# The front of two expert layers: router by column tile, ranks in five products, gathers by halves, weight splits between copies

### What does this kernel compute?

```python
def hierarchical_moe(h, w_router_grp, b_router_grp, w_router_exp, b_router_exp,
                     w_gate, w_up, w_down):
    hf = h.reshape(B * S, D)                                   # 256 x 1024
    grp_prob = jax.nn.softmax((hf @ w_router_grp + b_router_grp).astype(f32), axis=-1)
    grp_w, grp_idx = lax.top_k(grp_prob, 1)
    exp_logits = (hf @ w_router_exp + b_router_exp).astype(f32).reshape(-1, N_GROUPS, EXPERTS_PER_GROUP)
    sel_logits = jnp.take_along_axis(exp_logits, grp_idx[:, :, None], axis=1)[:, 0]
    top_logit, top_idx = lax.top_k(sel_logits, TOP_K_IN_GROUP)
    top_w = jax.nn.softmax(top_logit, axis=-1) * grp_w
    ...
    for g in range(N_GROUPS):
        a = jnp.einsum('nd,edf->nef', hf, w_gate[g])
        u = jnp.einsum('nd,edf->nef', hf, w_up[g])
        y = y + jnp.einsum('nef,efd->nd', jax.nn.silu(a) * u * comb[:, g, :, None], w_down[g])
    return y.reshape(B, S, D)
```

### What was edited?

The router's products go chunk by chunk of `h` for both token halves, with the bias first, and the first half's turns stand between them; the second half's turns follow the rank products, which are five in place of seven. VectorE takes the low part of the first half before the ranks and that of the second after the selection matrices. The gathers of the three small tiles go in four pieces in place of two, the products of one gather are ordered by part and half, and the last piece and the shares are moved behind the first unit's up product. The high and low splits of the first turn's weights stand between the gathers' copies, and those of the second turn stand in units 0 and 1. In the first of the two layers, one part of the preparation of the next layer's modulation is moved behind the second half's turns.

```diff
-RT_PE = {"logits": 1, "tokens": 2, "ranks": 3, "gather": 4, "shares": 8, "selT": 9, "out": 10}
-RT_N = 13
+RT_PE = {"logits": 1, "tokens": 2, "ranks": 3, "tokens_1": 4, "gather": 5, "shares": 11, "selT": 12, "out": 13}
+RT_N = 16
+GA_N = 6
 RT_DVE = {"group": 1, "order": 2, "select": 4, "top": 5, "shares": 6, "cw": 7}
...
                 eng.wait_ge(S["chunk_ok"], KT * (SIDX[s] - 1) + k + 1)
+        def gathered_part(n):
+            if n < 2:
+                return (slice(4 * n, 4 * n + 4), slice(0, T)), PS[:, 2 * n:2 * n + 2, :].rearrange("p a (b c) -> p (a b) c", c=T)
+            b = (4, 0, 2, 4)[n - 2]
+            return (slice(2 * n - 4, 2 * n - 2), slice(T, SLOTS_N)), PS[:, b:b + 2, 0:SLOTS_N - T]
...
             def moe(l):
                 norm(("moe", l), E["sq"], E["rs"], 1)
-                act.wait_ge(S["rt_pe"], RT_N * l + RT_PE["tokens"])
                 for t in range(TT):
+                    act.wait_ge(S["rt_pe"], RT_N * l + RT_PE["tokens_1" if t else "tokens"])
                     A(tok_hi[:, t], PS[:, 2 * t:2 * t + 2, :].rearrange("p a b -> p (a b)"), ACT.Copy).then_inc(S["tok_hi"], 1)
...
                 gathered(0)
                 gathered(1)
-                gathered(2)
-                gathered(3)
                 act.wait_ge(S["rt_dve"], 7 * l + RT_DVE["top"])
                 for t in range(TT):
                     A(E["gx"][:, t], E["lg"][:, t, 0:NG], ACT.Exp, bias=E["sc"][:, t, 0:1], accum_out=E["sc"][:, t, 1:2])
                 A(E["sc"][:, :, 2:3], E["sc"][:, :, 3:4], ACT.Exp).then_inc(S["rt_exp"], 1)
-                for turn in range(2):
-                    for p in range(3):
-                        weights_hi(turn, p)
+                weights_hi(0, 0)
+                gathered(2)
+                weights_hi(0, 1)
+                gathered(3)
+                gathered(4)
+                weights_hi(0, 2)
+                gathered(5)
                 u0 = NU * l
                 for u in range(NU + 3):
...
                         act.wait_ge(S["rt_pe"], RT_N * l + RT_PE["selT"])
                         A(selT[:].rearrange("p a b -> p (a b)"), PS[:, 0:3, :].rearrange("p a b -> p (a b)")[:, 0:TILES * T], ACT.Copy)\
                             .then_inc(S["st_ev"], 1)
+                    if u == 0:
+                        weights_hi(1, 0)
+                        weights_hi(1, 1)
                     if u < NU and MU_LAST[MU[u][0]] == u and MU[u][0] + 2 < NE:
                         weights_hi(MU[u][0] + 2, 0)
                         weights_hi(MU[u][0] + 2, 1)
...
             def moe(l):
                 norm(("moe", l), E["rs"])
-                if l == 0:
-                    ada_mod(1, 0, 2, 5)
                 lg, sc = E["lg"], E["sc"]
                 V.memset(lg[:, :, NG:8], NEG)
                 V.memset(E["cnt"], -1.0)
...
                 V.tensor_tensor(E["oh"], io(NG), E["gf"][:, :, 0:1].to_broadcast([P, TT, NG]), ALU.is_equal).then_inc(S["rt_dve"], 1)
-                for t in range(TT):
+                def token_rest(t):
                     dve.wait_ge(S["tok_hi"], TT * l + t + 1)
                     V.tensor_tensor(tok_lo[:, t], PS[:, 2 * t:2 * t + 2, :].rearrange("p a b -> p (a b)"), tok_hi[:, t].bitcast(F32),
                                     ALU.subtract).then_inc(S["tok_lo"], 1)
+                V.tensor_scalar(E["base"][:, 1], cc("iota")[:, 0:NG], float(P), float(BIG_TILES * P), ALU.mult, ALU.add)
+                token_rest(0)
                 dve.wait_ge(S["rt_pe"], RT_N * l + RT_PE["ranks"])
                 iota, bf, base = cc("iota"), E["bf"], E["base"]
-                V.tensor_copy(E["cnt"][:, 0:NG], PS[:, 6, 272:272 + NG])
...
                 V.tensor_scalar(first[:], E["ordf"], float(EPG), None, ALU.mult).then_inc(S["rt_dve"], 1)
-                dve.drain()
-                V.tensor_scalar(base[:, 1], base[:, 1], float(P), float(BIG_TILES * P), ALU.mult, ALU.add)
+                V.scalar_tensor_tensor(base[:, 1], base[:, 0], -float(P), base[:, 1], ALU.mult, ALU.add)
                 dve.drain()
                 V.scalar_tensor_tensor(base[:, 2], iota[:, 0:NG], bf[:, 0:1], base[:, 1], ALU.not_equal, ALU.mult)
...
                                            ALU.mult, ALU.add)
                 dve.drain()
+                dve.wait_ge(S["rt_pe"], RT_N * l + RT_PE["tokens_1"])
                 for t in range(TT):
                     V.tensor_tensor(sel[:, t], iota.unsqueeze(1).to_broadcast([P, TILES, P]),
                                     E["posm"][:, t].unsqueeze(2).to_broadcast([P, TILES, P]), ALU.is_equal).then_inc(S["rt_dve"], 1)
+                token_rest(1)
+                if l == 0:
+                    ada_mod(1, 0, 2, 5)
...
                         hi, lo = (dn_hi[:, turn % 2, q], dn_lo[:, turn % 2, q]) if p == 2 else \
                             (gu_hi[:, turn % 2, 2 * p + q], gu_lo[:, turn % 2, 2 * p + q])
                         V.tensor_tensor(lo, raw[:, m % MOE_RAW], hi.bitcast(F32), ALU.subtract).then_inc(S["mo_lo"], 1)
-                for turn in range(2):
-                    for p in range(3):
-                        weights_lo(turn, p)
+                gathered(0)
+                gathered(1)
+                weights_lo(0, 0)
+                gathered(2)
+                weights_lo(0, 1)
+                gathered(3)
+                gathered(4)
+                dve.wait_ge(S["rt_exp"], l + 1)
...
+                gathered(5)
                 dve.wait_ge(S["rt_pe"], RT_N * l + RT_PE["shares"])
-                V.tensor_copy(E["cw"], PS[:, 4, 0:TILES * 8].rearrange("p (a b) -> p a b", b=8)).then_inc(S["rt_dve"], 1)
+                V.tensor_copy(E["cw"], PS[:, 7, 0:TILES * 8].rearrange("p (a b) -> p a b", b=8)).then_inc(S["rt_dve"], 1)
                 dve.drain()
                 u0 = NU * l
...
                     if 1 <= u <= NU:
+                        if u == 1:
+                            weights_lo(1, 2)
                         dve.wait_ge(S["hht_hi"], u0 + u)
                         V.tensor_tensor(hht_lo[:, (u - 1) % 2], PS[:, 6 + (u - 1) % 2, 0:FE].rearrange("p (f c) -> p f c", c=P),
                                         hht_hi[:, (u - 1) % 2].bitcast(F32), ALU.subtract).then_inc(S["hht_lo"], 1)
+                    if u == 0:
+                        weights_lo(1, 0)
+                        weights_lo(1, 1)
                     if u < NU and MU_LAST[MU[u][0]] == u and MU[u][0] + 2 < NE:
                         weights_lo(MU[u][0] + 2, 0)
...
-                            pe.wait_ge(S["chunk_ok"], KT * SIDX[s] + k + 1)
-                        mm(PS[:, 6, 64 * t:64 * t + NG + NE], h[:, k, P * t:P * t + P], E["wr"][:, k], start=k == 0, stop=False)
-                    last = mm(PS[:, 6, 64 * t:64 * t + NG + NE], ones[0:1, :], row[:, l, 0:NG + NE], start=False, stop=True)
+                    mm(PS[:, 6, 64 * t:64 * t + NG + NE], ones[0:1, :], row[:, l, 0:NG + NE], start=t == 0, stop=False, skip_group_check=True)
+                def turn_token(t, k):
+                    return nc.tensor.transpose(PS[:, 2 * t + k // 4, P * (k % 4):P * (k % 4) + P], h[:, k, P * t:P * t + P], ident)
+                for k in range(KT):
+                    pe.wait_ge(S["chunk_ok"], KT * SIDX[s] + k + 1)
+                    for t in range(TT):
+                        last = mm(PS[:, 6, 64 * t:64 * t + NG + NE], h[:, k, P * t:P * t + P], E["wr"][:, k], start=False, stop=k == KT - 1,
+                                  skip_group_check=True)
+                    if k < KT - 1:
+                        turn_token(0, k)
                 last.then_inc(S["rt_pe"], 1)
-                for t in range(TT):
-                    for k in range(KT):
-                        last = nc.tensor.transpose(PS[:, 2 * t + k // 4, P * (k % 4):P * (k % 4) + P], h[:, k, P * t:P * t + P], ident)
-                last.then_inc(S["rt_pe"], 1)
+                turn_token(0, KT - 1).then_inc(S["rt_pe"], 1)
                 pe.wait_ge(S["rt_dve"], 7 * l + RT_DVE["group"])
...
-                mm(PS[:, 6, 256:256 + NG], ones, oh[:, 0], start=True, stop=False)
-                mm(PS[:, 6, 256:256 + NG], cc("sufneg"), oh[:, 0], start=False, stop=True)
-                mm(PS[:, 6, 264:264 + NG], ones, oh[:, 0], start=True, stop=False)
-                mm(PS[:, 6, 264:264 + NG], ones, oh[:, 1], start=False, stop=False)
-                mm(PS[:, 6, 264:264 + NG], cc("sufneg"), oh[:, 1], start=False, stop=True)
-                mm(PS[:, 6, 272:272 + NG], ones, oh[:, 0], start=True, stop=False)
-                mm(PS[:, 6, 272:272 + NG], ones, oh[:, 1], start=False, stop=True).then_inc(S["rt_pe"], 1)
-                pe.wait_ge(S["tok_lo"], TT * (l + 1))
-                pe.wait_ge(S["rt_dve"], 7 * l + RT_DVE["select"])
+                both = oh.rearrange("p a b -> p (a b)")
+                mm(PS[:, 6, 256:256 + 2 * NG], ones, both, start=True, stop=False, skip_group_check=True)
```

(128 more changed lines are left out.)

### What does the profiler show before the change?

The page is one execution under the profiler, slowest core; times in us unless marked ns, Lnnn a source line. Parts: engine busy times, 40 slices in busy tenths (PEclk is TensorE's granted clock), DMA queues, the critical chain, the costliest instruction groups (busy, mean ns, idle before and its releaser), DMA issues.

```text
span 3368.8 us, 46436 instructions
## 1 busy us (share of the span) xinstructions
PE 3199.8 (95%) x15800; PEld 2686.9 (80%) x15800; DVE 2241.7 (67%) x4506; ACT 1456.3 (43%) x2135; POOL 162.7 (5%) x297
## 2 busy tenths in 40 slices
PE   6989999998999996999999999999699999999998
PEld 5678887767888786889888888888588988888887
DVE  5557776444677645389866666665548986666666
ACT  2436665333566524113334444443412334444444
POOL 2100000100000000050000000000014000000000
PEclk8979999997999997999999999999799999999999
DMA  8648887643788640342455555544033245555553
GB/s 307 229 148 291 295 296 258 230 153 124 286 297 294 235 158 32 108 140 74 136 192 187 189 187 188 187 162 161 25 119 130 73 157 192 187 188 187 187 187 125
DMA packets 167144, 614.76 MB, mean 182 GB/s; under 512 B 18752, under 2 KB 18784, under 8 KB 166096
## 3 DMA queue, kind: packets, MB, share of 16 engines
q1 hardware_dynamic: 151632, 551.62, 47.7%
q0 software_dynamic: 15360, 61.16, 4.8%
HBM read 611.66 MB, written 1.05 MB: 182 GB/s over the span
## 4 chain that ended last, share of the span: by engine, by line
PE 84%; DVE 10%; ACT 2%; DVEq 2%; DMA 1%; issue 1%; POOL 0%; ACTq 0%; POOLq 0%
PE PS L1505 14%; PE PS L1507 13%; PE PS L1506 13%; PE PS L2012 10%; PE PS L1533 10%; PE PS L2013 5%; PE PS L1994 4%; PE PS L1975 4%; PE PS L1545 2%; DVE arena L1375 1%; DVE arena L1376 1%; DVE arena L1382 1%; PE PS L2003 1%; PE PS L1555 1%; PE PS L1739 1%
## 5 line engine op out<-in xcount | busy, mean ns | idle before, releaser
L2012 PE MATMUL PS<-x_lh,w_hi 128*128 128x512 f32 x1472 | 525.3, 397 | 0.0
L915 DVE TENSOR_TENSOR w_lo<-arena,w_hi 128x1024 fp32r<-128x1024 f32 x440 | 521.0, 1219 | 1.5
L534 ACT ACTIVATE w_hi<-arena 128x1024 fp32r<-128x1024 f32 x440 | 444.0, 1049 | 116.6 <-PE PS L1507 64.5
L2013 PE MATMUL PS<-x_lh,w_lo 128*128 128x256 f32 x1472 | 412.8, 280 | 0.0
L1505 PE MATMUL PS<-w_hi,pw_hi 128*128 128x512 f32 x1024 | 406.1, 397 | 6.7 <-DVE w_lo L915 6.2
L1507 PE MATMUL PS<-w_hi,pw_lo 128*128 128x512 f32 x1024 | 402.4, 393 | 0.0
L1506 PE MATMUL PS<-w_lo,pw_hi 128*128 128x512 f32 x1024 | 400.4, 391 | 0.0
L2012 PEld LDWEIGHTS PS<-x_lh,w_hi 128*128 128x128 f32 x1472 | 276.5, 188 | 66.2
L1146 DVE TENSOR_TENSOR gu_lo<-raw,gu_hi 128x1024 fp32r<-128x1024 f32 x256 | 297.3, 1220 | 30.6 <-ACT gu_hi L625 30.5
L2013 PEld LDWEIGHTS PS<-x_lh,w_lo 128*128 128x128 f32 x1472 | 277.6, 189 | 7.1
L1533 PE MATMUL PS<-x,arena 128*128 128x256 f32 x1152 | 261.9, 388 | 10.9 <-ACT x L691 10.3
(11 more groups left out here) (408 smaller groups left out, 5137.6 us busy)
## 6 DMA issues: line engine op xcount, KB each, us to landing
raw<-in_w_gu SPq DMA_DIRECT2D x256, 512.0 KB, 5.4
arena<-in_u_t SPq DMA_DIRECT2D x256, 512.0 KB, 4.5
arena<-in_v_t SPq DMA_DIRECT2D x256, 512.0 KB, 3.5
arena<-in_w SPq DMA_DIRECT2D x152, 512.0 KB, 3.5
raw<-in_w_down SPq DMA_DIRECT2D x128, 512.0 KB, 5.3
arena<-in_w_ada POOLq DMA_DIRECT2D x96, 512.0 KB, 7.2
arena<-in_tab POOLq DMA_DIRECT2D x2, 1664.0 KB, 15.0
arena<-in_x POOLq DMA_DIRECT2D x2, 1632.0 KB, 10.3
```

What stands on the lines that cost most here:

```text
L534: A(w_hi[:, m % RING], ring[:, m % RING], ACT.Copy).then_inc(S["hi_done"], 1)
L915: V.tensor_tensor(w_lo[:, m % RING], ring[:, m % RING], w_hi[:, m % RING].bitcast(F32), ALU.subtract)\
L2012: mm(PS[:, 4 + j % 4, :], hi, x_lh[:, :, k], start=k == 0, stop=False)
L2013: last = mm(PS[:, 4 + j % 4, T:2 * T], lo, x_hi[:, k], start=False, stop=k == KT - 1)
```

### What were the times without the change?

| | before |
|---|---|
| time, median of three | 3373.88 us |
| the profiled execution: its own time | 3370.65 us |
| the profiled execution: span in the trace | 3368.8 us |
| mean granted TensorE clock | 0.964 |
| TensorE (PE) busy | 3199.8 us, 95% |
| VectorE (DVE) busy | 2241.7 us, 67% |
| ScalarE (ACT) busy | 1456.3 us, 43% |
| chain that ended last, by engine | PE 84%, DVE 10%, ACT 2% |

### What did the forecast say?

TensorE was taken to bound the kernel, waiting at each expert layer's front; 5 + 4.4 = 9.4 us in the second layer and 5 + 3.4 = 8.4 in the first, 17 to 18 together, gave 3356.5 us, range 3350 to 3364.

### What happened to the run time?

The kernel needs nearly the same time, 0.18% less.

| | before | after |
|---|---|---|
| time, median of 20 runs each | 3371.93 us | 3365.97 us |
| profiled execution: own time | 3370.65 us | 3363.87 us |
| profiled execution: span | 3368.8 us | 3362.1 us |
| PE, DVE, ACT busy | 3199.8, 2241.7, 1456.3 us | 3196.1, 2240.8, 1455.0 us |

The ratio after to before is 0.9982, with a 95% interval of 0.9975 to 0.9988: about 6 us less, where 17 were forecast. The forecast started from 3373.88 us, the median of the first three executions; over 20 the kernel before is 2 us lower.

What follows compares the result with a forecast made beforehand.

Steps and rivals of the forecast that it cites:

- Ahead of the gathers: From logits to gathers, half the turns, one token split and a vector step leave the path: 4.4 us, 3.4 in first layer.
- The router's logits: Logits end where they did, about 1 us later in the first layer, where bias and seven turns add up.
- To unit 0: Interleaved weight splits and later last piece and shares start unit 0 15.3 us after gathers begin, not 21.5: 6.2 us.
- From unit 0 to unit 2: About 3.5 us of TensorE work and some 3 us wait given back; unit 2 37 us after gathers' begin, not 42.
- 5 us kept: In each expert layer, the gain from the gathers' begin to unit 2's start: about 37 us instead of 42.
- The wait ahead of unit 2: Unit 2 waits some 3 us: the second turn's six splits, about 7.2 us, precede the first hidden value's low part.
- Starving of the units by the weights: Later second-turn splits leave the raw ring behind; units 3 to 8 starve 10 us a layer: 3376 us; slower: 0.04.

### Why was the prediction wrong in size?

The prediction said faster, 3356.5 us in 3350 to 3364; the change measured 3365.97 against 3371.93. The direction was right and the size was three times too large.

The main cause of the measured outcome: only the first half of the change, what it does to router, turns, ranks and the order of VectorE's work ahead of the gathers, brings a gain. Alone it took 3362.22 us against 3370.92 of the kernel before. The second half (gathers in more pieces, weight splits between the copies, the last gather piece and the shares behind unit 0) took 3372.81 us alone. In the changed kernel it starts unit 0 earlier by 7.7 us more in the first layer and by 6.3 in the second, and by the end of unit 2's up product 9.4 and 9.1 us of the lead are lost again: in each layer 3.6 us for the moved gather piece and shares and 3.6 us for two new waits (3.2 us ahead of unit 2, 0.4 ahead of unit 1); the rest, 2.3 and 2.0 us, stands where products ran longer at the lower granted clock than before.

- **Ahead of the gathers: near in size, by other terms.** The prediction expected 3.4 us in the first layer and 4.4 in the second; measured were 4.2 and 4.7. The wait for the selection matrices, 6.9 us before, is gone in the first layer and 2.3 us in the second. The router's logits were forecast to end 1 us later in the first layer and at the same time in the second; they ended 8.5 us after the first chunk of `h` in both, where before it was 9.4. The bias products (1.14 us at the end before) now stand ahead of the first chunk's products, and the turns between the products cost almost nothing: four of the router's matmul records and the turn behind them took 0.96 us, where four without a turn took 0.94 (7.55 us for 32). In the first layer the gathers came 0.8 us later than in the second: the modulation's columns, 3.20 us on TensorE, stand directly ahead of them.
- **To unit 0: right, in the first layer 1.5 us too careful.** 15.3 us were forecast from the first gather to unit 0; measured were 13.8 and 15.0 (before: 21.5 and 21.2).
- **From unit 0 to unit 2: this step failed. The forecast of the new kernel was near, the reading of the old one was wrong.** Unit 2 was forecast 37 us after the gathers' begin; measured were 35.2 and 38.5. But the prediction compared this with 42 us, by taking the matmul at 269.51 us for unit 2's first. That matmul is a down product; unit 2 starts at 263.56, behind the turns of the selection matrices, 36.1 us after the gathers' begin (35.6 in the second layer). So "5 us kept" in each layer should have been 0.9 us lost, and the sum 2.5 + 3.5 = 6 us in place of 17 to 18. The error put 5.9 us, a unit's up product, into each layer's gain. The prediction's own terms spoke against it: 6.2 us gained to unit 0, less 3.5 us of moved work and 3 us of wait, leaves 0.3 us lost and not 5 kept. That the corrected sum is just the 6.0 us measured is in part luck: from the gathers to unit 2 the first layer won 0.9 us and the second lost 2.9, and the clock moved the rest.
- **The wait ahead of unit 2: right in size.** Some 3 us were forecast for the splits ahead of the first hidden value; 3.2 were measured in both layers. With the two low splits of down weights moved behind the hidden value's low part and nothing else changed, the wait was gone and the kernel took 3354.40 us against 3370.92 of the kernel before, 16.5 us less where the whole change was 6.0 less. The two waits are 6.4 of these 10.5 us; the rest was not taken apart over several executions, and in the first layer's trace it is the granted clock (2.6 us at unit 2, 1.6 us at the layer's end).
- **A term was missing: the granted clock.** After that wait the first layer's unit 2 ran at clock 0.66 and its up product took 8.37 us. With TensorE given useless turns in the wait it took 5.74 us at 1.00, with the same start, in one execution; since the same wait without turns was not followed by the lower clock in the second layer either, this does not show that the turns did it. In the second layer the clock was lower in units 0 and 1, which with the work between them took 2.1 us longer than in the first. The Trainium skill, "TensorE: Matmul & The Clock Gate", section "HAM oscillation — how this bites in real kernels", describes how a long enough idle gap puts TensorE back to its lower clock, so that the work behind the gap pays for it. The trace agrees in the first layer only: the wait was 3.2 us in both, and the second layer's unit 2 ran at 1.00.
- **Starving of the units by the weights, the forecast's way to the other side: did not come.** Behind unit 2's up product TensorE waited in neither kernel until the last down product's 1.9 us, and in the first layer the distance from the hidden value that comes next to the scatter is within 0.2 us of before.

### What carries over to other kernels?

Before a gain is carried past an anchor in a trace, find the anchor in both kernels by something that happens once (here the turns of the selection matrices), or by the operands of the matmul, not by the first matmul that fits. Then add up the terms once more: here they did not give the gain that was carried on. Starting a pipelined stage earlier by moving work into it gains only what stays off its bounding engine: the shares ran beside VectorE's weight splits before the change and cost nearly nothing there (4.44 us from 244.35, after which TensorE still waited 0.2 us for the splits, with unit 0 at 248.98), and behind unit 0 they and the last gather piece cost their full 3.6 us. When splits are moved into a pipeline's first steps, put the pipeline's own small hand-over (0.4 us here) ahead of the bulk (2.4 us).

### What did the runs show of the hardware?

A wait of the same length does or does not lower the granted clock, from one layer or one execution to the next. In the second expert layer's last down product a wait of 1.9 us was followed by products at 0.43 us in the kernel before and at 0.23 us in the kernel after, with the same code: 1.6 us of difference. In the kernel after, the 3.2 us wait ahead of unit 2 was followed by some twelve products at 0.43 us in the first layer and by none in the second; with the later half of the change alone it was the other way round, none in the first and some six in the second. The Trainium skill, "TensorE: Matmul & The Clock Gate", says in Part 1 that the number of matmuls at the lower clock at a kernel's start varies from run to run for the same kernel; behind these waits it varies too, from none to twelve. A difference of 2 us between two traces of this kernel may therefore be clock and not code, and it shows as the granted clock of the stretch.

With the later half of the change the lower clock also came at unit 1. In four layers of the four executions with the moved gather piece and shares, unit 1's first products took 0.43 us each; in the four other layers of these executions, and in all four without the move, they took 0.23 us. Whether the moved work, the 0.4 us wait ahead of unit 1 or something earlier did it was not tested.
